# HGRN phase of a decoder layer: one half chunk of projection placed after the head instead of ahead of the own states

**Profile.** How to read it: one execution, slowest core, us unless ns; L and a number is a source line. 1 busy time by engine, 2 the same in 40 slices (tenths; PEclk the granted TensorE clock), 3 DMA queues, 4 the chain that set the end, 5 groups by cost and what they waited for, 6 DMA issues and landing times. The chain is left out here.

```text
span 1928.4 us, 34551 instructions
## 1 busy us (share of the span) xinstructions
PE 1886.4 (98%) x13648; PEld 1814.0 (94%) x13648; DVE 726.8 (38%) x1271; ACT 355.9 (18%) x876; POOL 460.1 (24%) x266
## 2 busy tenths in 40 slices
PE   7999999999999999999999999999999999999898
PEld 6999998999999999999999999998999999999897
DVE  6223123123222316655755664657200132211523
ACT  5121121122022110111011011122111221111321
POOL 2321222122122121222212222132333333333300
PEclk9999999999999999999999999999999999999999
DMA  5424315322432330221121122123422232212522
GB/s 157 112 68 93 111 53 109 89 74 48 127 92 63 76 94 23 68 67 39 50 67 45 55 66 61 32 79 144 134 68 67 79 103 84 84 56 84 206 89 88
DMA packets 240804, 159.25 MB, mean 83 GB/s; under 512 B 35277, under 2 KB 226125, under 8 KB 240716
## 3 DMA queue, kind: packets, MB, share of 16 engines
q1 hardware_dynamic: 202844, 124.16, 22.7%
q10 hardware_dynamic: 37872, 33.79, 5.3%
HBM read 123.48 MB, written 34.44 MB: 82 GB/s over the span
## 5 line engine op out<-in xcount | busy, mean ns | idle before, releaser
L232 PE MATMUL psum<-x_hi,w_hi 128*128 128x384 f32 (+1 forms) x2496 | 820.8, 334 | 9.6 <-PEq L129 2.8
L232 PE MATMUL psum<-x_lo,w_hi 128*128 128x384 f32 (+1 forms) x2496 | 804.3, 327 | 0.0
L232 PEld LDWEIGHTS psum<-x_hi,w_hi 128*128 128x128 f32 x2496 | 469.9, 188 | 23.5 <-issue 13.8
L232 PEld LDWEIGHTS psum<-x_lo,w_hi 128*128 128x128 f32 x2496 | 470.3, 188 | 0.0
L232 PE MATMUL psum<-x_hi,w_lo 128*128 128x384 f32 (+1 forms) x2496 | 461.3, 326 | 0.0
L206 POOL CAST w_hi<-w_raw 128x1024 fp32r<-128x1024 f32 (+1 forms) x128 | 136.7, 1068 | 1343.7 <-PE psum L232 1063.2
L232 PEld LDWEIGHTS psum<-x_hi,w_lo 128*128 128x128 f32 x2496 | 418.0, 188 | 0.0
L208 POOL TENSOR_TENSOR w_lo<-w_raw,w_hi 128x1024 fp32r<-128x1024 f32 (+1 forms) x128 | 310.4, 2425 | 10.2
L2023 ACT ACTIVATE a_feature<-psum 128x384 f32<-128x384 f32 (+1 forms) x100 | 45.2, 452 | 355.1 <-PE psum L232 355.1
L2135 DVE TENSOR_TENSOR a_prob<-psum,band 128x128 f32<-128x128 f32 (+1 forms) x64 | 21.5, 378 | 204.8 <-PE psum L1829 203.6
L232 PE MATMUL psum<-mb_y_hi,w_hi 128*128 128x384 f32 (+1 forms) x192 | 62.2, 329 | 2.4 <-DVE mb_y_lo L695 2.4
(11 more groups left out here) (249 smaller groups left out, 2074.0 us busy)
## 6 DMA issues: line engine op xcount, KB each, us to landing
w_raw<-in_w_in SPq DMA_DIRECT2D x104, 512.0 KB, 3.9
s_cached<-in_cache_kv_w SPq DMA_DIRECT2D x128, 64.0 KB, 2.6
s_cached<-in_cache_kv_w SPq DMA_DIRECT2D x64, 128.0 KB, 2.4
merged_rows<-c_ext ACTq DMA_DIRECT2D x15, 544.0 KB, 3.1
a_feature<-group_weights SPq DMA_DIRECT2D x12, 512.0 KB, 6.2
spare<-branch_outputs SPq DMA_DIRECT2D x10, 544.0 KB, 5.4
branch_outputs<-b_gate ACTq DMA_DIRECT2D x8, 544.0 KB, 3.1
c_ext<-merged_rows SPq DMA_DIRECT2D x8, 544.0 KB, 3.8
```

The source lines that it names most:

```text
L232: mm = pe.matmul(psum[:, c, 0:n], w[:, s, k, :], x[:, k, t0:t0 + n], start=step is first, stop=step is last)
```

**Timings so far.**

| what | value |
|---|---|
| median of 3 runs | 1929.24 us (1926.02 to 1930.52) |
| the profiled execution: its time, its span | 1930.2 us, 1928.4 us |
| TensorE busy over the span | 1886.4 us (98%) |
| VectorE, ScalarE, GpSimd busy | 726.8, 355.9, 460.1 us |
| one head of the loop, 883.20 to 952.40 us: stretch, TensorE, VectorE, ScalarE busy | 69.20, 69.11, 42.53, 9.74 us |
| granted TensorE clock in that stretch | 1.00 |

**Computes.**

```python
z = jnp.einsum('bld,dn->bln', xn, w_in)                 # all columns of all branches
f = lb + (1.0 - lb) * jax.nn.sigmoid(bfg)               # forget, per head 128 columns
o_b, s_new = hgrn2_chunked(bq, 1.0 - f, bi, jnp.log(f), s0)   # S_t = diag(f_t) S_{t-1} + (1-f_t) (x) i_t ; o_t = S_t^T q_t
o_b = rmsnorm(o_b, hgrn_norm)                           # per head
y_b = o_b * jax.nn.silu(bg)
```

**Change tried.** In the loop over heads 0 to 6 the count `own`, between `k_rows` and `own_states`, goes from 2 to 1, and the count `after`, behind `back`, from 3 to 4. The half chunks keep their order, so at `own_states`, `outputs` and `back` TensorE is one half chunk less far in the list than before. The last head is as it was.

```diff
                         with pe.Fori(0, BH - 1) as i:
-                            head(i, (1, (1, 1, 1, 1, 2, 1, 1, 1), 2, 4, 5, 3))
+                            head(i, (1, (1, 1, 1, 1, 2, 1, 1, 1), 1, 4, 5, 4))
                         head(BH - 1, (1, (1, 1, 1, 1, 2, 1, 1, 1), 3, 5, 6, 0))
```

**Predicted.** The prediction took TensorE to bound the heads (busy 69.11 of 69.20 us). Its sum was 7 heads x (0.1 + 1.05) = 8 us, so 1929.2 + 8.1 = 1937.3 us, range 1933.5 to 1940.5 us.

**Effect.** The edit hardly moved the run time (+0.49%).

The changed kernel is slower: 1939.11 us (1934.74 to 1942.49, 7 runs) against 1930.48 us (1925.79 to 1932.36, 7 runs) of the kernel before beside it. The ratio is 1.0049, 95% interval 1.0034 to 1.0064, so 6.6 to 12.4 us.

The account below looks back on a forecast made before the run.

Parts of the forecast that it names:

- That sum: Back transposes: VectorE's product ends 8.67 + 2.08 = 10.75 us after the outputs, so TensorE waits about 1.05 us.
- The way to "not slower": Root follows the last value chunk less closely, slack absorbs the shift, small waits shrink; ends near 1929 us.
- the longer tail: Half chunks behind the back transposes, now one more; predicted to cover nothing that was waiting.
- the two parts: Waits of TensorE per head: about 0.1 us at the own states, about 1.05 us at the back transposes.

**Why the prediction was right.**

The forecast was 1937.3 us, 8.1 us or 0.42% over the kernel before; measured were 1939.11 against 1930.48 us, a ratio of 1.0049 (1.0034 to 1.0064).

The main cause of the loss is a new wait of TensorE ahead of the back transposes, about 1.08 us in each of the seven heads of the loop. Their input hangs on the RMSNorm's square root, and ScalarE takes that root only after it has emptied the last value chunk of the next head. With one half chunk fewer done before the outputs, that chunk comes one 384-column half, 2.08 us, later after them, and eats the 1 us of slack that the transposes had. With only ScalarE's order changed, so that the square root (and the store of states, which stands directly ahead of it) comes before that chunk, a head fell from 70.47 to 69.37 us and the kernel to 1930.05 us, against 1927.81 us of the kernel before on that chip. With two half chunks again ahead of the own states, and only the outputs and the back transposes one half chunk earlier in the list, most of the loss was there: 70.27 us a head, against 69.19 before, and 1938.46 us.

Point by point:

- The prediction took TensorE to bound the heads, so that a better order could win almost nothing. Nothing spoke against it: TensorE was idle 0.09 us of 69.20 us in a head before, and the fourth half chunk behind the head gave nothing back.
- VectorE's product, which the back transposes read, was to end 10.75 us after the outputs instead of 8.67. It ended 10.75 us after them. TensorE's wait was put at 1.05 us; the transposes started 1.04 us later after the outputs (10.88 against 9.84 us), and with the outputs and the back moved alone the head grew by 1.08 us. The profile shows only 0.84 us of idle time there, because it counts from the end of the matmul ahead, and before the change the transposes had started 0.17 us ahead of that end.
- That sum took for granted, without saying so, that the product keeps its 2.00 us. It did (1.99 us): GpSimd's subtraction, inside which the product starts in both kernels, also starts 2.08 us later after the outputs (7.13 instead of 5.05 us). The prediction did not weigh this, so here it had luck: with the root put ahead of the chunk the product took 1.36 us.
- The wait of the own states for VectorE's copy of the key rows was put at 0.1 us. With the own states moved alone a head grew by 0.17 us (69.36 against 69.19), 1.2 us in all. This small term was a little low: it had no part for the own states themselves, which took 0.10 us longer in the changed kernel (1.98 against 1.88 us from their first matmul to the next group), with weight loads that no longer began ahead of the matmuls.
- From the end of VectorE's work to TensorE's start the prediction allowed 0.15 us. The changed kernel's trace shows 0.13 us at both places (916.36 to 916.49 us, and 889.69 to 889.82 us).
- The way to "not slower", that the slack would absorb the shift and the longer tail would shrink small waits among the levels, did not come about: a head grew by about the sum of the two parts, 1.25 us when each was run alone, 1.28 us together.

**What to carry to other kernels.**

Where an engine is full, moving a piece of its filler work can win back no more than its idle time, here 0.09 us of 69.20 us a head; the question is which partner now comes too late. A piece of filler is not neutral: another engine works through its results in order, and whatever stands behind them in that engine's queue (here a square root behind an emptied chunk) moves with them. Here one moved half chunk cost 1.08 us a head in this way. So count slack from the event that both sides hang on, here the end of the outputs, and follow each in-order queue back from the wait.

**What the runs showed of the hardware.**

VectorE's product over the normed rows (128x1152, both inputs in SBUF) changed its own time with its start. In the kernel before and in the changed one it took 2.00 and 1.99 us; with the square root early in the changed kernel it took 1.36 us. The difference goes with where GpSimd's weight split stands, a cast and a subtraction that part the next weights into high and low parts. In the changed kernel the product starts inside GpSimd's subtraction; with the square root early it starts ahead of GpSimd's cast, and then the cast takes 1.49 instead of 1.04 us. First fence, GpSimd in the kernel before; second, in the changed kernel; third, in the changed kernel with the square root early.

```profile
911.11 2.40 POOL L208 TENSOR_TENSOR w_lo<-w_raw,w_hi 128x1024 fp32r<-128x1024 f32 x1
```

```profile
911.62 1.04 POOL L206 CAST w_hi<-w_raw 128x1024 fp32r<-128x1024 f32 x1 [11.69 <-PE psum L232]
912.74 2.40 POOL L208 TENSOR_TENSOR w_lo<-w_raw,w_hi 128x1024 fp32r<-128x1024 f32 x1
```

```profile
909.61 1.49 POOL L206 CAST w_hi<-w_raw 128x1024 fp32r<-128x1024 f32 x1 [11.69 <-PE psum L232]
```

Whichever came second was stretched: 912.74 + 2.40 = 915.14 us is when the subtraction ends, and the product ends 1.22 us later. The kernel before with the square root early shows both at once: the product starts inside the cast (910.11 to 911.15 us) and takes 1.80 us, and the subtraction that starts inside the product takes 3.38 instead of 2.40 us.

```profile
910.55 1.80 DVE L1588 TENSOR_TENSOR b_o_rows<-b_o_rows,b_rms 128x1152 f32<-128x1152 f32 x1
...
911.23 3.38 POOL L208 TENSOR_TENSOR w_lo<-w_raw,w_hi 128x1024 fp32r<-128x1024 f32 x1
```

The Trainium skill's page "SBUF — State Buffer", section "Who interferes with whom", says that a VectorE instruction with two SBUF inputs contends with a GpSimd instruction that reads SBUF, and that the order of issue decides which of the two blocks. These traces agree, with 1.99 against 1.36 us and 1.49 against 1.04 us. In the changed kernel that part of the product's time, some 0.6 us, stood on the path to the new wait. What it adds to the loss was not tried by itself.

The activation table for the square root takes 1.28 us to load, and the load does not wait for the root's input: with the square root early in the kernel before, the load started at 904.10 us, and the root at 909.96 us, after 4.58 us of waiting for VectorE. ScalarE there:

```profile
904.10 1.28 ACT L1271 ACT_TABLE_LOAD   x1 [0.50 <-issue]
909.96 0.30 ACT L1271 ACTIVATE b_rms<-b_ssq,eps 128x9 f32<-128x9 f32 x1 [4.58 <-DVE b_ssq L1585]
```

In the changed kernel the load stands behind the value chunk, at 912.49 us, when the sum of squares has been ready for 3.1 us; so its 1.28 us are on the path to the wait.
